# The prompt tile taken out of step with the sample tiles in a two-layer trunk kernel

## The chip, the cores and the metric

The kernel runs on one core of a Trainium2 chip. The metric is the device time of one execution in microseconds, as the median of several runs. The engines are TensorE (PE, its weight loads PEld), VectorE (DVE), ScalarE (ACT), GpSimd (POOL) and SyncE (SP). Each works through its own list of instructions in order, and they meet at semaphores only. SP issues the loads and stores, POOL issues the gathers.

## What is computed

Five tiles of 128 tokens (tile 0 is the prompt, tiles 1 to 4 the sample) go through two layers. In each layer a token mixer with three branches is followed by PEER, a mixer that looks up 128 experts for each token:

```python
def layer(x, cond, lw, rope, ctx_cache):
    sh1, sc1, g1, sh2, sc2, g2 = jnp.split(jax.nn.silu(cond) @ lw['w_mod'] + lw['b_mod'], 6, axis=-1)
    h = rmsnorm(x, lw['g_attn_norm']) * (1 + sc1) + sh1
    mix, new_ctx = branches(h, lw, rope, ctx_cache)
    x = x + g1 * mix
    h = rmsnorm(x, lw['g_ffn_norm']) * (1 + sc2) + sh2
    x = x + g2 * peer(h, lw['w_pq'], lw['peer_keys'], lw['peer_u'], lw['peer_v'])
    return x, new_ctx
...
        act = jax.nn.gelu(jnp.einsum('thkd,td->thk', u_tab[eidx], hb).astype(jnp.float32))
        return jnp.einsum('thk,thkd->td', (gate * act).astype(hb.dtype), v_tab[eidx])
```

`branches` holds the latent attention (keys of the sample and of two cached context tiles), the gated MLP over chunks and the windowed attention; their outputs are gated, merged and projected. The prompt attends to itself alone, and the sample to itself and to the cache: no sample result needs a prompt result, in either layer, nor the other way round. What binds them is the order of the program.

## The kernel before

All engines run over one list, `ITEMS`, that `schedule()` writes; each engine picks the items that it has a part in. So an item's place in the list is its place on every engine. An item is a tuple: its kind, the layer, then tile, head or chunk.

Kinds that matter here. `mod`: the conditioning vectors, 24 blocks of weights in each layer. `n1`, `hT1`: norm and transpose. `kv`, `cq`, `u`, `v`, `qc`, `kc`: the input projections (8 matmuls for a tile); `ukv` the keys and values from the latent (for seven key tiles, two of them from the cache), `uq` the queries, `vm` the chunk mixing. `sqr` sums squares on DVE, POOL turns the sum into a reciprocal root, and `ckvN`, `kaN`, `qaN`, `vN`, `kcN`, `qcN` apply it on DVE. `kaT`, `kcT`, `ckvT`, `cqT` are transposes.

A head of attention goes `s` (scores on PE, maximum on DVE, L1346; exponential on ACT, L1069), `PT` (transpose on PE, copied out by ACT, L1076), `O` on PE. With four sample tiles, two mixers and eight heads that is 64 units in a layer. `g`, `p`, `mT`, `o`, `n2`, `hT2` merge, project and norm again (`merge()`); `pq`, `sc` and `tk1` score the expert keys and take the top 16 (`route()`); `tk2`, `tkx`, `tkg` choose the 128 experts of a tile (`choose()`).

Then come the slots, 128 for each tile. For one slot POOL asks for a gather of 128 expert rows of 2048 columns (1.05 MB) into a buffer of a ring; `E` is the dot product on DVE (L1455), `Ea` three short activations on ACT (L1116 a Gelu, L1118, L1122 a diagonal), and `Emm` four 64x64 matmuls on PE (L985) that add the weighted rows into the accumulators. `Emm` stands 1.6 slots behind its `E` (`LAG`). When `Emm` is done, POOL may ask for the next gather into the buffer. The order of the gathers on POOL is one loop over all 640 slots of a layer, at the place of the first `qT`.

The list of a layer is: norm and inputs of all five tiles; attention, merge and route of the prompt; attention of the sample, with `choose` of the prompt among its units; then the 640 slots. The class `Line` places other work at positions between slots: merge and route of sample tiles 1 and 2 with tile 0's slots (positions -3 to 118), of tiles 3 and 4 with tile 1's and 2's (118 to 320), `choose` of each tile before its slots, and in layer 0 the `mod` items of layer 1 (400 to 630). Layer 1 begins when layer 0's last slot is done:

```python
        line.slots(l)
        line.spread(-3, 118, pieces(merge(l, 1) + route(l, 1, 1)))
        line.spread(140, 236, choose(l, 2))
        line.spread(118, 320, pieces(merge(l, 2) + route(l, 2)))
        line.spread(322, 372, choose(l, 3))
        if l == 0:
            line.spread(400, 630, mod_items(1))
        line.spread(390, 490, choose(l, 4))
```

Weights are loaded by SP in blocks of up to 1.05 MB into a ring of three, each when the block that lay there has been used for the last time. Blocks of the inputs are loaded once in a layer, those of merge and route once for each of the three groups (0), (1, 2), (3, 4). Six gather buffers are there when a layer's slots begin; five more become free as merge and route of the sample finish (11 from slot 320 of a layer on). PSUM's banks 0 to 3 hold the accumulators while slots run; before that, attention takes its pairs of banks from three.

## Time and profile before

| | us |
|---|---|
| three runs | 5144.47, 5150.96, 5152.95 |
| median | 5150.96 |
| span of the profiled execution | 5145.4 |

| engine | busy us | share of the span |
|---|---|---|
| PE | 3978.3 | 77% |
| DVE | 2905.9 | 56% |
| ACT | 1635.7 | 32% |
| POOL | 1556.1 | 30% |

The profile gives no time of the profiled execution other than its span; the median of the three runs is 5.6 us above it. The gathers move 1342.26 MB of 1640.19 MB, and the DMA rate is 421 GB/s in most of the slices in which slots run and under 100 GB/s while the inputs and attention run. Busy shares are means over stages with different limits, so the windows further down cut the span at the stages: the first slot's dot product starts at 729.8 us, layer 0's last at 2625.3, layer 1's first at 3298.6 and the last of all at 5134.0.

### The profile page before, as it was taken

What the parts mean: (1) busy time and instruction counts of PE and PEld (TensorE: products, weight loads), DVE (VectorE), ACT (ScalarE), POOL (GpSimd) and SP (SyncE); (2) the same over time, 40 slices, a digit from 0 to 9 for tenths busy, and PEclk for the clock granted to TensorE, in tenths of its full rate; (3) what the DMA queues carried; (4) which work ended last, traced back from release to release, by engine and by line L of the source; (5) the groups of instructions that cost most, each with busy time, mean ns of one, the idle gap of its engine ahead of it and who ended that gap; (6) DMA issues with size and microseconds to landing.
All of it is one profiled execution on the core that took longest, in us unless ns stands there. A gap on an engine that the chain in (4) does not pass through costs nothing.

```text
span 5145.4 us, 62465 instructions
## 1 busy us (share of the span) xinstructions
PE 3978.3 (77%) x20366; PEld 1626.3 (32%) x20366; DVE 2905.9 (56%) x6315; ACT 1635.7 (32%) x4867; POOL 1556.1 (30%) x1453
## 2 busy tenths in 40 slices
PE   5988899778887666666679889997788887666666
PEld 3555653332223211111134556533322232111111
DVE  3543544675666676654445434446756667766544
ACT  0211542223333333333322115422233333333333
POOL 0210012233334444343312100132333344444432
PEclk8989999988999977666779899998889998677666
DMA  7126049899999999999941260498899999999998
GB/s 281 48 78 236 7 167 399 344 339 372 421 406 409 420 421 421 421 421 421 421 183 48 99 221 1 179 398 340 341 373 421 411 409 413 421 421 421 421 421 357
DMA packets 232449, 1640.19 MB, mean 319 GB/s; under 512 B 26688, under 2 KB 28864, under 8 KB 36800
## 3 DMA queue, kind: packets, MB, share of 16 engines
q0 software_dynamic: 184320, 1342.26, 63.8%
q1 hardware_dynamic: 47808, 293.94, 15.0%
q8 instruction: 166, 2.72, 0.2%
q14 instruction: 155, 1.27, 0.1%
HBM read 1632.82 MB, written 3.28 MB: 318 GB/s over the span
## 4 chain that ended last, share of the span: by engine, by line
PE 37%; DMA 35%; DVE 17%; issue 5%; ACT 4%; DVEq 2%; POOL 1%; SPq 0%; ACTq 0%; POOLq 0%
DMA arena<-in_experts,arena 30%; PE ps L751 12%; PE ps L985 8%; DVE sq L1455 6%; DMA front<-in_experts,arena 3%; PE ps L936 3%; PE ps L961 3%; DMA arena<-in_weights 2%; PE ps L888 2%; PE ps L949 2%; PE ps L913 2%; PE ps L900 1%; ACT arena L1122 1%; DVE arena L1185 1%; DVE negm L1346 1%
## 5 line engine op out<-in xcount | busy, mean ns | idle before, releaser
L985 PE MATMUL ps<-arena 64*64 64x512 f32 x9040 | 1569.3, 777 | 828.2 <-ACT arena L1122 813.5
L724 POOL DMA_INDIRECT arena<-in_experts,arena x1130 | 1261.1, 1116 | 2774.9 <-PE ps L985 1891.6
L1455 DVE CUSTOM_DVE_ANT_0 sq<-arena 128x1024 f32<-128x1024 f32 x1130 | 1386.1, 1227 | 909.4 <-DMA arena<-in_experts,arena 831.3
L985 PEld LDWEIGHTS ps<-arena 64*64 64x64 f32 x9040 | 312.8, 156 | 1923.1 <-issue 1900.5
L1116 ACT ACTIVATE arena<-arena 128x1 f32<-128x1 f32 x1280 | 258.4, 202 | 2073.9 <-DVE arena L1455 2058.2
L751 PE MATMUL ps<-arena 128*128 128x512 f32 (+3 forms) x1920 | 819.3, 574 | 21.9 <-DMA arena<-in_weights 20.0
L1122 ACT ACTIVATE arena<-ident,arena 128x128 f32<-128x128 f32 x1280 | 513.9, 402 | 91.8 <-issue 3.4
L751 PEld LDWEIGHTS ps<-arena 128*128 128x128 f32 x1920 | 360.3, 195 | 467.5 <-issue 427.0
L1118 ACT ACTIVATE arena<-arena 128x1 f32<-128x1 f32 x1280 | 376.7, 294 | 92.1 <-issue 5.2
L961 PE MATMUL ps<-arena 128*128 128x256 f32 (+1 forms) x1536 | 349.3, 372 | 6.3 <-issue 2.3
L961 PEld LDWEIGHTS ps<-arena 128*128 128x128 f32 x1536 | 251.7, 199 | 183.4 <-issue 150.5
L985 PE MATMUL ps<-front,arena 64*64 64x512 f32 x1200 | 210.6, 776 | 110.4 <-ACT arena L1122 106.3
L1455 DVE CUSTOM_DVE_ANT_0 sq<-front,arena 128x1024 f32<-128x1024 f32 x150 | 184.0, 1227 | 107.9 <-DMA front<-in_experts,arena 96.5
L724 POOL DMA_INDIRECT front<-in_experts,arena x150 | 156.7, 1045 | 282.1 <-PE ps L985 277.2
L936 PE MATMUL ps<-arena 128*128 128x512 f32 x480 | 230.1, 609 | 0.0
L1346 DVE TENSOR_REDUCE negm<-ps 128x1 f32<-128x768 f32 (+4 forms) x160 | 118.5, 744 | 188.7 <-PE ps L888 132.1
L888 PE MATMUL ps<-arena 96*128 96x512 f32 (+7 forms) x576 | 202.1, 464 | 4.7 <-ACT arena L1058 2.4
L706 POOL TENSOR_SCALAR ss<-ss 128x1 f32<-128x1 f32 (+2 forms) x84 | 32.2, 383 | 490.6 <-DVE ss L1268 263.1
L1069 ACT ACTIVATE arena<-ps,negm 128x768 f32<-128x768 f32 (+4 forms) x160 | 116.9, 731 | 196.6 <-DVE negm L1346 196.1
L949 PE MATMUL ps<-arena 128*128 128x512 f32 x320 | 160.4, 638 | 2.3 <-issue 2.3
L1183 DVE MAX8 arena<-arena 128x8 f32<-128x128 f32 (+1 forms) x240 | 81.3, 339 | 128.0 <-ACT arena L1099 113.3
L900 PE MATMUL ps<-ident,arena 128*128 128x128 f32 x704 | 112.9, 287 | 51.7 <-ACT arena L1069 50.2
(159 smaller groups left out, 3039.4 us busy)
## 6 DMA issues: line engine op xcount, KB each, us to landing
arena<-in_weights SPq DMA_DIRECT2D x242, 1024.0 KB
arena<-in_experts,arena POOLq DMA_INDIRECT x1130
arena<-mod_rows SPq DMA_DIRECT2D x24, 512.0 KB, 7.1
arena<-in_weights SPq DMA_DIRECT2D x8, 576.0 KB
arena<-in_keysT SPq DMA_DIRECT2D x4, 1024.0 KB, 12.9
arena<-in_g_norm SPq DMA_DIRECT2D x6, 512.0 KB, 9.4
arena<-in_weights SPq DMA_DIRECT2D x4, 768.0 KB
arena<-in_weights SPq DMA_DIRECT2D x6, 512.0 KB
```

What stands on the lines that cost most here:

```text
L724: pool.indirect_dma_start(out=ring[BUF[n]], out_offset=None, in_=ins["experts"], in_offset=bass.IndirectOffsetOnAxis(ap=index(t)[:, slot:s ...
L751: last = MM(dst[:, 0:cols], lhs[:, k, :], w[:, k % 4, :], start=k == 0, stop=k == DK - 1)
L888: last = MM(dst[:, c * P:(c + n) * P + sink], q, run[0:w, g, ks[c] * P:(ks[c] + n) * P + sink], start=True, stop=not masks)
L936: last = MM(dst, oT(t)[:, 4 * (bc // 2) + k, :], w[:, k, :], start=k == 0, stop=k == 3)
L949: last = MM(dst, merged(t)[:, k * P:(k + 1) * P], w[:, k % 4, :], start=k == 0, stop=k == DK - 1)
L961: last = MM(out, w[:, q % 2 * 8 + k, :], hT_of(ts)[:, :, k, :], start=k == 0, stop=k == DK - 1)
L985: last = MM(acc[h][to:to + 64, c * 512:(c + 1) * 512], diag[n % 4][lo:lo + 64, lo:lo + 64], ring[BUF[n]][lo:lo + 64, D + c * 512:D + (c + ...
L1116: A(gel[:, c:c + 1], dots[:, c:c + 1], ACT.Gelu_apprx_tanh)
L1118: A(wts[:, c:c + 1], gel[:, c:c + 1], ACT.Copy, scale=gate(n // SLOTS % NT)[:, s:s + 1])
L1122: A(diag[n % 4], ident[:], ACT.Copy, scale=wts[:, c:c + 1]).then_inc(diag_done, 1)
L1346: V.tensor_reduce(negm[:, c:c + 1], psum(item)[:, 0:n], AX.X, ALU.max, negate=True).then_inc(max_ready, 1)
L1455: V.tensor_tensor_reduce(out=sq[:], in0=ring[BUF[n]][:, 0:D], in1=h2_of_slot(n), scale=1.0, scalar=0.0, op0=ALU.mult, op1=ALU.add, accum_o ...
```

## The change

The work on the prompt tile is shifted against that on the sample tiles. Layer 1's whole chain for the prompt (inputs, attention, merge, route: positions 412 to 560; `choose`: 561 to 598) stands among layer 0's slots of the sample, and layer 1's `mod` items move up to 322 to 410. The sample's attention in layer 0, and its norm, inputs and attention in layer 1, stand among the prompt's 128 slots (positions up to 118, together with merge and route of tiles 1 and 2). At layer 0's start, the prompt's attention is woven with `u`, `v` and `vm` of all tiles; the sample's `kv`, `kc`, `ukv` and what follows from them (`late(0)`) come after the prompt's route, woven with the prompt's `choose`. The weights of the inputs are loaded a second time where prompt and sample use them far apart: SP's list holds 281 blocks of weights instead of 260, 16.1 MB more.

Memory is laid out anew. The rows `x` of the sample tiles serve as two gather buffers for part of the time: `xst` stores them after layer 0, `xload` brings them back. Every buffer of the ring has stretches in which it is free: 4 buffers serve while the sample's attention runs, 6 or 7 in most of layer 0's tiles 1 to 4, 10 near their end, and 11 again late in layer 1. The accumulators take two banks instead of four, so that each holds both halves of the columns; attention's pairs come from two places in PSUM instead of three. POOL's gathers now stand in the list at the place where what they wait for is done, among the `sqr` items.

```diff
+def late(l):
+
+    s = [("ctx", l)]
+    s += loop(SAMPLE, lambda t: [("kv", l, t), ("sqr", l, "ckvN", t)], lambda t: ("ckvN", l, t)) + [("ckvN", l, SAMPLE[-1])]
+    s += loop(SAMPLE, lambda t: [("kc", l, t), ("sqr", l, "kcN", t)], lambda t: ("kcN", l, t)) + [("kcN", l, SAMPLE[-1])]
+    s += [("ckvT", l, SAMPLE[0])]
+    kts = SAMPLE + CTX
+    for i, k in enumerate(kts):
         s += [("ukv", l, k, 0), ("sqr", l, "kaN", k), ("ukv", l, k, 1)]
-        s += [("cqN", l, k)] if k < NT else []
-        s += [("ckvT", l, k + 1)] if k + 1 < NT else [("cqT", l, k + 1 - NT)]
-        s += [("kaN", l, k)]
-        s += [("kaT", l, k - 1)] if k else []
-        s += [("u", l, k)] if k < NT else [("uq", l, k - NT, 0), ("uq", l, k - NT, 1), ("sqr", l, "qaN", k - NT)] + ([("qaN", l, k - NT - 1)] if k > NT else [])
...
+    units = [(t, m, h) for t in tiles for m in ((1, 0) if prompt else (0, 1)) for h in range(H)]
...
+    def slots(self, l, when):
+
         n = l * NT * SLOTS
         for s in range(NT * SLOTS):
-            self.put(s, [("E", n + s)])
-            self.put(s + .4, [("Ea", n + s)])
-            self.put(s + LAG, [("Emm", n + s)])
+            self.put(when(s), [("E", n + s)])
+            self.put(when(s + .4), [("Ea", n + s)])
+            self.put(when(s + LAG), [("Emm", n + s)])
         for t in range(NT):
             end = (t + 1) * SLOTS - 1 + LAG
-            self.put(end + .1, [("ea", l, t), ("ex", l, t)])
-            after = [("sw", l, t), ("ew", l, t)] + ([("g2", l, 1)] if t == 0 else []) + ([("y", t)] if l == L - 1 else [])
-            self.put(end + 2.1, after)
...
+FRONT = 118
...
+    bare = [("u", 0, t) for t in TILES] + v_loop(0, TILES) + [("vm", 0, t) for t in TILES]
+    return s, bare
...
+    s, bare = start_items()
+    units = attention(0, (0,))
+    first = units.index(("ob", 0, 0))
+    s += weave(bare, units[:first]) + units[first:] + [("rows2", 0, 0), ("keys", 0, 0)]
+    s += merge(0, 0) + route(0, 0)
+    line = Line()
+    width = NT * SLOTS
     for l in range(L):
-        s += norm_and_inputs(l) if l else with_mods(norm_and_inputs(l), mod_items(0, (2, 3, 4, 5)))
-        s += attention(l, (0,)) + [("rows2", l, 0), ("keys", l, 0)]
-        s += merge(l, 0) + route(l, 0) + [("sink", l, 1)]
-        s += attention(l, (1, 2, 3, 4), choose(l, 0)) + [("rows2", l, 1), ("keys", l, 1), ("g2", l, 0)]
-        line = Line()
-        line.slots(l)
-        line.spread(-3, 118, pieces(merge(l, 1) + route(l, 1, 1)))
-        line.spread(140, 236, choose(l, 2))
-        line.spread(118, 320, pieces(merge(l, 2) + route(l, 2)))
-        line.spread(322, 372, choose(l, 3))
+        at = l * width
+        line.put(at - 40, [("rows1", l, 1)] if l else [])
+        front = late(l) if l == 0 else normed(l, SAMPLE) + early(l, SAMPLE) + late(l)
+        begin = at + (4 if l else 0)
         if l == 0:
-            line.spread(400, 630, mod_items(1))
-        line.spread(390, 490, choose(l, 4))
-        s += line.items()
+            line.spread(at - 14, at, weave(choose(0, 0), front))
+            front = [("constld", 1)]
+        front += attention(l, SAMPLE) + ([("consts", 1)] if l == 0 else [])
+        tail = [("rows2", l, 1), ("keys", l, 1), ("g2", l, 0)] + pieces(merge(l, 1))
+        tail.insert(50, ("xload", l, 1))
+        line.spread(begin, at + FRONT, front + tail + pieces(route(l, 1, 1)))
+        line.slots(l, lambda p, at=at: at + p)
+        second = pieces(merge(l, 2))
+        second.insert(50, ("xload", l, 2))
+        line.spread(at + 118, at + 320, second + pieces(route(l, 2)))
...
+        _take(_it, min((4, 6) if _heads else (2, 4, 6), key=lambda b: max(_used[b:b + 2])), 2)
...
+STRETCHES = [
+    [(("n1", 0, 4), None)],
+    [(("n1", 0, 4), None)],
+    [(("n1", l, 2), ("xload", l, 1)) for l in range(L)],
+    [(("n1", l, 4), ("xload", l, 2)) for l in range(L)],
+    [(("om", 0, 4, 1), ("n1", 1, 1)), (("om", 1, 4, 1), None)],
+    [(("om", 0, 4, 1), ("n1", 1, 1)), (("om", 1, 4, 1), None)],
+    [(("om", 0, 4, 1), ("n1", 1, 1)), (("om", 1, 4, 1), None)],
+    [(("pq", 0, 1, 15), ("hT1", 1, 1)), (("pq", 1, 1, 15), None)],
+    [(("pq", 0, 2, 15), ("hT1", 1, 3)), (("pq", 1, 2, 15), None)],
+    [(("tk1", 1, 0, 15, 0), ("kaT", 1, 1)), (("o", 1, 4, 1), None)],
+    [(("tk1", 1, 0, 15, 0), ("kaT", 1, 1))],
+    [(("tk1", 1, 0, 15, 0), ("kaT", 1, 1)), (("n2", 1, 4), None)],
+    [(("n2", 1, 4), None)],
+    [(("sc", 1, 2, 15), None)],
+]
...
+        ZT, W0 = 0, NT * 1792
+        HT0 = W0 + NU * UNIT
+        RK = HT0 + 4 * D
+        RS = RK + 11554
+        RB = RS + 6416
+        CH = RB + 4096
+        IG = CH + 888
+        G2 = IG + 1024
+        arena = sb("arena", [P, G2 + D])
...
+        ring = [ar(RB, 2048), ar(RB + 2048, 2048)] + [x_pair(g).rearrange("p t n -> p (t n)") for g in (1, 2)]
+        ring += [rs(2048 * r, 2048) for r in range(3)] + [ar(HT0 + 2048 * r, 2048) for r in range(2)] + [rk(2048 * r, 2048) for r in range(5)]
...
+        acc = [ps[:, h, :] for h in range(2)]
...
+                elif kind == "xst":
+                    t = item[1]
+                    sp.wait_ge(*ready("ew", 0, t))
+                    sp.dma_start(stayed[t - 1], x[:, t, :]).then_inc(x_stored[(t - 1) // 2], 16)
+                elif kind == "xload":
+                    gid = item[2]
+                    sp.wait_ge(slot_used, FINAL_IN[1 + gid, l] + 1)
                     if l:
-                        sp.wait_ge(*ready("n2", 0, NT - 1))
-                        sp.wait_ge(slot_used, max(FINAL_IN[0, 9], FINAL_IN[0, 10]) + 1)
-                    for dst, k in ((scale1, 1), (shift1, 0)):
...
+                for n in ASKED.get(item, ()):
+                    l, t, slot = n // (NT * SLOTS), n // SLOTS % NT, n % SLOTS
+                    if slot % 32 == 0:
+                        pool.wait_ge(*ready("tk2", l, t, slot // 32, 5))
+                    if SAME[n] is not None:
+                        pool.wait_ge(slot_used, SAME[n] + 1)
+                    if FIRST_IN[STRETCH[n]] == n:
+                        before = STRETCHES[BUF[n]][STRETCH[n][1]][0]
+                        pool.wait_ge(*(full if before[0] in ("pq", "o", "sc") else ready)(*before))
+                        if l and BUF[n] in (2, 3):
+                            pool.wait_ge(x_stored[BUF[n] - 2], 32)
+                    pool.indirect_dma_start(
+                        out=ring[BUF[n]], out_offset=None, in_=ins["experts"],
+                        in_offset=bass.IndirectOffsetOnAxis(ap=index(t)[:, slot:slot + 1], axis=0)
+                    ).then_inc(row_land[BUF[n]], 16)
...
+                            last = MM(acc[h][to:to + 64, :], diag[n % 4][lo:lo + 64, lo:lo + 64],
```

What the engines get to do, at three places.

ACT in layer 0's sample attention, where a sample tile's units go from the first mixer to the second (the exponential gets narrower there). L1069 and L1225 are the exponential of a head, L1076 and L1232 the copy of the transposed head, L1270 to L1276 the three activations of a slot. Before:

```order
L1069 ACTIVATE arena,rsum<-ps,negm 128x768
L1076 ACTIVATE arena<-ps 128x768
L1069 ACTIVATE arena,rsum<-ps,negm 128x513
L1076 ACTIVATE arena<-ps 128x768
L1069 ACTIVATE arena,rsum<-ps,negm 128x513
L1076 ACTIVATE arena<-ps 128x512
```

After:

```order
L1225 ACT_TABLE_LOAD
L1225 ACTIVATE arena,rsum<-ps,negm 128x768
L1232 ACTIVATE arena<-ps 128x768
L1225 ACTIVATE arena,rsum<-ps,negm 128x768
L1232 ACTIVATE arena<-ps 128x768
L1270 ACT_TABLE_LOAD
L1270 ACTIVATE arena<-arena 128x1
L1272 ACTIVATE arena<-arena 128x1
L1276 ACTIVATE arena<-ident,arena 128x128
L1225 ACT_TABLE_LOAD
L1225 ACTIVATE arena,rsum<-ps,negm 128x641
L1232 ACTIVATE arena<-ps 128x768
```

The slots' activations now stand between the heads', and each change from the Gelu to the exponential and back has an ACT_TABLE_LOAD. The list of ACT holds 240 of them, and 22 before; 97 of the 240 stand in this stretch, 72 in layer 1's sample attention, 34 in the prompt's attention of layer 1, 20 where the prompt's attention of layer 0 is woven with `u` and `v`.

DVE at the `choose` of the prompt in layer 0. L1346 is the maximum of a head; L1183 to L1190 and L1337 to L1344 are a top 16; L1162 and L1316 begin the norm of the keys. Before:

```order
L1346 TENSOR_REDUCE negm<-ps 128x1 x5
L1417 TENSOR_TENSOR arena<-arena 128x512
L1418 CAST arena<-arena 128x64
L1346 TENSOR_REDUCE negm<-ps 128x1 x2
L1183 MAX arena<-arena 128x8
L1185 MAX_INDEX arena<-arena 128x8
L1186 MATCH_REPLACE sq<-arena 128x256
L1188 MAX arena<-sq 128x8
L1190 MAX_INDEX arena<-arena,sq 128x8
L1346 TENSOR_REDUCE negm<-ps 128x1 x3
```

After:

```order
L1576 TENSOR_TENSOR arena<-arena 128x512
L1577 CAST arena<-arena 128x64
L1409 COPY arena<-arena 128x8x32
L1425 TENSOR_TENSOR sq<-arena 128x768
L1427 TENSOR_REDUCE ss<-sq 128x8
L1337 MAX arena<-arena 128x8
L1339 MAX_INDEX arena<-arena 128x8
L1340 MATCH_REPLACE sq<-arena 128x256
L1342 MAX arena<-sq 128x8
L1344 MAX_INDEX arena<-arena,sq 128x8
L1316 TENSOR_TENSOR arena<-arena,rstd 128x768
L1318 TENSOR_TENSOR arena<-arena,gains 128x768
```

The choice stood among the heads of the sample's attention; it stands among the keys' norms of the sample now, ahead of the first slot.

SP from the last merge and route of layer 0's slots on. `128x2048` is a block of 1.05 MB. Before, the first thirty are those of group 2, the 21 of 128x2048 after the bias are 21 of layer 1's 24 `mod` blocks, and what follows them is wanted after layer 0's last slot:

```order
L605 DMA arena<-in_weights 128x2048 x30
L637 DMA arena<-in_b_mod 2x12x128 x4
L605 DMA arena<-in_weights 128x2048 x8
L644 DMA mod_rows<-arena 2x4x128 x4
L605 DMA arena<-in_weights 128x2048 x13
L605 DMA arena<-in_weights 128x1152 x2
L605 DMA arena<-in_weights 128x1536
```

After, a part of the loads for the prompt in layer 1, all wanted among layer 0's slots:

```order
L747 DMA arena<-in_weights 128x1536
L747 DMA arena<-in_weights 128x2048 x3
L827 DMA out_new_mla_ckv<-arena 128x256
L828 DMA out_new_mla_krope<-arena 128x32
L747 DMA arena<-in_weights 128x1152 x2
L747 DMA arena<-in_weights 128x2048 x2
L747 DMA arena<-in_weights 128x1024 x2
L747 DMA arena<-in_weights 128x2048 x2
L747 DMA arena<-in_weights 128x1024
L747 DMA arena<-in_weights 128x2048 x2
```

These loads have moved from the time in which no slots run to the time in which gathers run.

## Rows read from the trace of the kernel before

**Rows 1.** Windows: us; busy PE, PEld, DVE, ACT, POOL; clock; DMA share; GB/s

```profile
98.00:331.00 233.00, 229.03 (x765) 131.06 (x765) 108.61 (x226) 41.56 (x80) 58.37 (x72) 1.00 0.18 61
331.00:376.00 45.00, 28.75 (x134) 20.51 (x132) 18.59 (x47) 16.42 (x57) 2.87 (x2) 0.59 0.11 37
376.00:480.00 104.00, 87.05 (x234) 42.48 (x233) 17.62 (x37) 6.41 (x11) 0.00 (x0) 0.91 0.71 252
480.00:718.00 238.00, 217.43 (x1705) 162.88 (x1705) 128.47 (x333) 119.06 (x242) 0.00 (x0) 0.99 0.10 36
718.00:962.00 244.00, 229.26 (x861) 77.71 (x859) 105.21 (x177) 64.91 (x202) 70.66 (x67) 0.98 0.98 392
962.00:1200.00 238.00, 174.89 (x880) 81.28 (x881) 178.73 (x522) 70.65 (x232) 73.06 (x66) 0.84 0.87 326
1200.00:2628.00 1428.00, 995.09 (x5568) 285.37 (x5572) 870.34 (x1786) 492.83 (x1603) 562.09 (x507) 0.80 1.00 414
2628.00:2660.00 32.00, 12.97 (x52) 8.18 (x47) 24.88 (x29) 5.28 (x6) 9.22 (x10) 0.50 0.34 113
2660.00:3770.00 1110.00, 976.76 (x4573) 522.94 (x4575) 557.32 (x1340) 318.73 (x824) 212.01 (x207) 0.92 0.53 201
3770.00:5136.00 1366.00, 980.62 (x4796) 265.71 (x4789) 854.31 (x1728) 492.40 (x1603) 561.28 (x507) 0.80 1.00 414
```

**Rows 2.** One of these windows, the slots' dot product alone (two records each)

```profile
718.00:962.00 244.00, 76.53 (x124) 0.98 0.98 392
```

**Rows 3.** A window with the slots' matmuls alone (eight records a slot)

```profile
730.00:1200.00 470.00, 153.11 (x1012) 29.57 (x1013) 0.91 0.93 360
```

**Rows 4.** ACT in order of time: start, duration, [idle before <- releaser]

```profile
4096.55 1.28 ACT L1103 ACT_TABLE_LOAD   x1
4098.37 0.31 ACT L1103 ACTIVATE arena<-arena 128x128 f32<-128x128 f32 x1 [0.54 <-DVEq L1441]
4098.70 1.28 ACT L1116 ACT_TABLE_LOAD   x1
4099.99 0.20 ACT L1116 ACTIVATE arena<-arena 128x1 f32<-128x1 f32 x1
...
4100.63 0.40 ACT L1122 ACTIVATE arena<-ident,arena 128x128 f32<-128x128 f32 x1
```

**Rows 5.** Groups in 480 to 718 us: xcount | busy, mean ns | idle

```profile
L1346 DVE TENSOR_REDUCE negm<-ps 128x1 f32<-128x768 f32 (+2 forms) x64 | 54.7, 858 | 74.0 <-PE ps L888 55.4 <-PE ps L893 16.8
L1069 ACT ACTIVATE arena<-ps,negm 128x768 f32<-128x768 f32 (+2 forms) x64 | 52.6, 822 | 86.8 <-DVE negm L1346 86.6
L1076 ACT ACTIVATE arena<-ps 128x768 f32<-128x768 f32 (+2 forms) x64 | 46.2, 723 | 0.7 <-PE ps L900 0.6
```

**Rows 6.** Groups by shape, whole span: PE's keys (L817), `kv`, `kc`

```profile
L817 PE MATMUL ps<-arena 128*128 128x512 f32 x112 | 50.5, 593 | 1.4 <-ACT arena L1019 1.4
...
L751 PE MATMUL ps<-arena 128*128 128x288 f32 x160 | 41.1, 420 | 0.9 <-DMA arena<-in_weights 0.9
...
L751 PE MATMUL ps<-arena 128*128 128x256 f32 x160 | 34.9, 379 | 0.0
```

**Rows 7.** Groups by shape, whole span: root, choice of experts, keys' norm

```profile
L708 POOL TENSOR_TENSOR rstd<-ss,mhalf 128x8 f32<-128x8 f32 x34 | 68.8, 2025 | 2.8
...
L1433 DVE TENSOR_TENSOR arena<-arena 128x512 f32<-128x512 f32 x80 | 55.5, 694 | 5.9
...
L1183 DVE MAX8 arena<-arena 128x8 f32<-128x256 f32 x80 | 34.1, 426 | 6.0
...
L1162 DVE TENSOR_TENSOR arena<-arena,rstd 128x768 f32<-128x768 f32 x24 | 23.0, 960 | 25.3 <-POOL rstd L708 24.4
...
L1173 DVE TENSOR_TENSOR sq<-arena,front 128x128 f32<-128x128 f32 x16 | 4.6, 285 | 0.0
```

**Rows 8.** DMA in 1200 to 2628 us: rate in 40 slices, bytes

```profile
GB/s 390 420 420 421 422 421 421 421 422 323 423 420 420 422 421 419 420 421 421 421 422 421 420 421 421 421 421 421 420 422 420 420 422 421 420 421 422 420 421 261
DMA packets 81483, 590.62 MB, mean 414 GB/s; under 512 B 9048, under 2 KB 9240, under 8 KB 9752
```

533 lines of the change are left out of this document (300 added, 233 removed).

## Prediction

> **What bounds the kernel now.** I cut the span into windows at the stages first, since the busy shares of the whole span mix unlike limits. [rows 1] reads as two kinds of stage. While slots run alone, DMA is the limit: in 1200 to 2628 us the DMA share is 1.00 at 414 GB/s, with PE at 995 of 1428 us and DVE at 870, and [rows 8] shows 420 to 422 GB/s in nearly every slice, those in which only seven buffers serve among them. While inputs and attention run, PE is the limit and DMA idles: PE is busy 229.03 of 233 us at the start, 217.43 of 238 in the sample's attention, and DMA's share there is 0.18 and 0.10. Between them, 718 to 962 (merge with 62 slots) is PE's with DMA at 0.98, and in 962 to 1200 (66 slots and route) DVE is the longest at 178.73 of 238. The rate of a slot alone is 1366 us / 512 = 2.67 us of DMA.
>
> So DMA stands idle for some 1000 of 5145 us, and the change fills that time with slots. But PE doesn't idle there. What can be gained is the DMA share of the PE stages; what must be paid is the slots' work on PE, DVE and ACT, and the bytes that move into the stretches where DMA is full. A slot costs DVE 76.53 / 62 = 1.24 us [rows 2] and PE 153.11 / 126.5 = 1.21 us [rows 3].
>
> **The change part by part**, in order of time, against the span of 5145.4 us.
>
> *Start and inputs.* The first 98 us stay. Of the 229 us of PE in 98 to 331 [rows 1], the sample's late inputs leave: `kv` of four tiles, 16 matmuls each of 41.1 / 160 us, 16.4; `kc` likewise from 34.9 / 160, 14; six of seven `ukv`, eight matmuls of 50.5 / 112 each, 21.6 [rows 6]; some 9 of transposes: 61. The prompt's attention comes in, 28.75 us of PE. 229 - 61 + 29 = 197, at the 0.98 busy share of that window 201, and its last units, when nothing is left to weave in, about 10: 211 instead of 233 + 45. The clock in 331 to 376 was 0.59, between the levels of 1.2 and 2.4 GHz, where PE waited in turn for ACT and DVE; woven in, I count it at full. Prompt merge and route: 104 as before.
>
> *The stretch before the first slot.* `late(0)` and the prompt's `choose` stand alone now. DVE does both. A choice is four turns of seven instructions of 0.69 and ten of about 0.42, with the small ones 10.7 us [rows 7]: 43. A key tile's norm is four instructions of 0.96, six of 0.29 and a copy, 5.9 us [rows 7]; six such and the norms of `kv` and `kc`: 45. With 7% between instructions 94; 13 for roots on POOL that nothing covers (2.03 us each, and 24 norms waited 24.4 us for it [rows 7]); 10 for the end of `choose` and the first gather: 117. Bounds: 94 if all waits are covered, 135 if each of six key tiles takes its full chain, 8.9. The first slot starts at 98 + 211 + 104 + 117 = 530 instead of 730.
>
> *Layer 0's sample attention, with 50 slots.* Alone it took 238 us, with ACT waiting 86.6 us for DVE's maximum [rows 5]. Now each unit in which a slot's `Ea` falls puts on ACT's row: exponential 0.82 and 0.1 to hand over, copy 0.72 [rows 5], `Ea` 1.04 from 4099.99 to the end of its last part, and two table loads of 1.28 [rows 4]: 5.3 us. PE's scores, DVE's maximum and ACT's exponential are one chain with two pairs of banks, so ACT rarely has work in stock; a unit without `Ea` takes 3.6. By ACT's order 97 loads are 48 units with: 48 x 5.3 + 16 x 3.55 + 14 of other copies = 325. Lower bound is PE: (217 + 48 x 1.21) / 0.96 = 287. Upper: a load as long as from 4096.55 to the exponential at 4098.37, 1.82 us [rows 4], +52. I take 1.28, since the Gelu behind the other load starts 0.01 us after its end; the 0.54 ahead of the exponential is named as a wait for DVE.
>
> The Trainium skill ("ScalarE: Activation LUTs", *What ACT_TABLE_LOAD costs*) puts a switch at some 2.7 us, a load of 1283 ns and a drain ahead of it. The trace agrees with the load and shows no drain: the second load starts 0.02 us after the activation before it ends [rows 4]. By the page, 169 switches in the two sample attentions would add an estimated 169 x 1.38 = 233 us, which is not in the sum.
>
> *Merge and route with tile 0's other slots.* Merge takes 38 slots, and 62 before, PE bound: 244 - 24 x 1.21 = 215. Route and the rest of the tile hold 40 and held 66; DVE-bound at 0.75: 238 - 26 x 1.24 / 0.75 = 195. Tile 0 together: 325 + 215 + 195 = 735, against 238 + 244 + 238 = 720 before. So the attention is not hidden: its time is spent once more, in slots that were not the limit.
>
> *Layer 0's tiles 1 to 4.* DMA bound. In come the prompt's chain of layer 1: by SP's list 16 blocks of inputs, 12.85 MB, 30 of merge and route, 31.5, and 9.4 of spills, mixing rows and keys: 53.7 MB beside 590.62 [rows 8], at 421 GB/s 128 us. PE's part there, about 250 us on top of 995, fits in 1556. Buffers are six at first: 10 us, between 0 (seven gave 421 GB/s) and the rival below. 1428 + 128 + 10 = 1566. The 34 loads of the prompt's attention are 44 us of ACT's room of 900. Covers: stores of `x` and their return are 0.5 MB each on SP, behind them stand weight blocks, and a ring of three of them (7.5 us of DMA time) covers a store; without it each of the four costs 1 to 3 us. POOL now has gathers among the roots: a gather that waits for a slot's matmuls holds up the root behind it. `Emm` stands before it in PE's list, so 0 to 2 us a time, taken as 0 here.
>
> *Layer 1's tile 0.* Four slots and the norm as in 2628 to 2660: 28. Early inputs of four tiles with 20 slots: PE's 229 less the 61 and some 37 of the prompt's own, (131 + 20 x 1.21) / 0.96 = 162. Late inputs: 30 for `kv` and `kc`, 8 for their last norms, 6 x 8.9 for the keys, 11 for their slots: 102. Attention with 35 slots and 72 loads: 36 x 5.3 + 28 x 3.55 + 14 = 304 (272 if PE sets it). Merge with 26 slots 200, route and tail with 32 182, worked out as in layer 0. Sum 978, against 32 + 1110 = 1142 before, which held the prompt's chain too.
>
> *The rest.* 512 slots with the same loads, 1366 + 3 for the reload of `x` [rows 1], and 9.4 behind 5136.
>
> **Sum:** 98 + 211 + 104 + 117 = 530; 530 + 735 + 1566 + 978 + 1369 + 9.4 = 5187 of span. The median of the runs lies 5.6 above the span shown: 5193. Against before, the end of tile 0 in layer 0 comes 65 us later (530 + 735 against 1200), tiles 1 to 4 take 138 longer, layer 1's tile 0 164 less, and the reload 3: 42 slower, 0.8%. The PE stages hold slots now, but their own work grows by what the slots put on PE, ACT and DVE there, and the bytes of the moved weights come on top where DMA is full.
>
> **Rivals.** *Hidden loads (faster).* In the sample's attention alone ACT waits 86.6 us in 64 units for the maximum [rows 5]. If the table loads fall into these waits (a load runs before the data are there), and each attention runs at PE's bound, layer 0's loses 38 us and layer 1's 32; if the late inputs run at DVE's own busy time, both stretches lose another 24 each: 118 less, 5075. For it: the load at 4096.55 was over 0.54 us before its data came [rows 4]. Against: the load for the exponential can start only behind the `Ea` in ACT's row, which itself waits for the dot product on DVE, and ACT's own work with the loads, 119 + 50 x 1.04 + 97 x 1.28 = 295 us, is longer than PE's 275. It decides from 52 us on: layer 0's attention at most 300 us and layer 1's at most 280. Chance 0.27.
>
> *Longer switches.* If each costs 1.82 us, as far as the row ahead of the exponential goes [rows 4], 0.54 x 169 = 91 more: 5284. Against: the row names DVE. Chance 0.09. By the figure of the Trainium skill ("ScalarE: Activation LUTs", the section named above) it would be an estimated 5426.
>
> *Starved gathers.* Six and seven buffers beside woven matmuls and weights give only the 392 GB/s of 718 to 962 [rows 1] in tiles 1 to 4: (590.62 + 53.7) / 0.392 = 1644 instead of 1566: 78 more, 5271. For it: a buffer stays taken while its matmuls wait behind other work on PE, and that window had six. Against: PE was 0.94 busy there, and would be 0.80 here. Chance 0.11.
>
> *Not as the text says.* Something in the new order holds the slots that I priced at nothing: a root behind a gather, accumulators of both halves in one bank, a load of SP behind the wait for `x`. At 2 us for each of some 50 places, 100 more: 5293. Chance 0.06.
>
> **How the numbers follow.** The forecast itself has 0.47, with a range of its own from 5135 to 5255: the attention's 287 and the late stretch's 94 below, half of the longer bounds above. A measurement of this kernel can tell about 0.2% from no change, 10 us: below 5141 is faster, above 5161 slower. Faster: the first rival's 0.27 and 0.05 of the forecast's lower end, 0.32. The same: 0.09, from the forecast's. Slower: 0.33 of the forecast and 0.26 of the other three, 0.59. The range goes from 5055, a little beyond the first rival, to 5300, beyond the others.
>
> **What would show it.** In the profile after: the first slot's dot product at about 530 (below 505: the late stretch is covered better than I say), that of slot 128 at 1265, the last of layer 0 at about 2830, that of slot 128 of layer 1 at 3810. Table loads in the sample's attentions with ACT busy for 0.9 of the time say that the loads are the bound; ACT with long waits for the maximum and PE at 0.96 say that the first rival holds. In tiles 1 to 4 slices at 420 GB/s bear the byte count out, 390 the starved gathers. A mean of the load above 1.3 us, or gaps behind it that no other engine explains, speak for the longer switch. Wrong altogether would be the forecast if PE stayed busy above 0.95 from the first slot of each layer to the end of route, or if the gathers in the mixed stretches held up attention rather than fill its gaps.

## The result: slower by 4%, and the profile after

The changed kernel takes 5355.28 us (median of 4 runs, 5340.31 to 5363.13), the kernel before 5149.41 in the same comparison: a ratio of 1.0395, 95% interval 1.0376 to 1.0414. The forecast was 5193 with a range that ended at 5300. The direction was as forecast, the size was not: 206 us slower instead of 42.

The windows of the trace after, cut at its own stages (columns as in [rows 1]: us; busy PE, PEld, DVE, ACT, POOL; clock; DMA share; GB/s):

```profile
98.00:313.00 215.00, 197.74 (x677) 108.09 (x679) 81.57 (x168) 59.85 (x114) 39.49 (x44) 0.94 0.19 68
313.00:417.00 104.00, 85.86 (x212) 40.28 (x213) 18.68 (x35) 6.82 (x10) 0.00 (x0) 0.91 0.72 263
417.00:572.00 155.00, 107.51 (x528) 80.27 (x528) 112.40 (x361) 29.79 (x73) 24.75 (x32) 0.84 0.30 107
572.00:919.00 347.00, 278.28 (x1791) 163.51 (x1789) 121.11 (x187) 273.96 (x449) 48.88 (x48) 0.86 0.44 148
919.00:1146.00 227.00, 210.75 (x728) 80.50 (x728) 80.86 (x144) 47.33 (x135) 40.37 (x40) 0.96 0.82 308
1146.00:1345.00 199.00, 144.38 (x671) 77.82 (x669) 142.16 (x459) 49.11 (x157) 42.14 (x41) 0.83 0.69 247
1345.00:2951.00 1606.00, 1150.04 (x6303) 388.27 (x6307) 981.53 (x2126) 566.47 (x1745) 591.84 (x529) 0.83 0.99 403
2953.00:3141.00 188.00, 160.90 (x541) 69.00 (x542) 92.56 (x157) 39.16 (x105) 66.16 (x62) 0.90 0.51 187
3141.00:3249.00 108.00, 87.46 (x404) 53.66 (x402) 72.92 (x158) 28.52 (x73) 35.16 (x39) 0.92 0.43 151
3249.00:3575.00 326.00, 262.35 (x1686) 160.77 (x1687) 103.30 (x156) 231.66 (x383) 34.21 (x35) 0.86 0.33 111
3575.00:3972.00 397.00, 325.89 (x1240) 153.96 (x1238) 199.09 (x562) 78.41 (x233) 61.41 (x60) 0.90 0.68 248
3972.00:5345.00 1373.00, 989.38 (x4802) 266.12 (x4800) 854.67 (x1731) 493.82 (x1603) 560.73 (x507) 0.79 1.00 412
```

In order: inputs with the prompt's attention woven in; the prompt's merge; its route, `late(0)` and `choose`; the sample's attention with 50 slots; merge with 38; route with 40; tiles 1 to 4 of layer 0; then layer 1: norm and early inputs, `late(1)`, the sample's attention with 35 slots, merge and route, and the 512 slots of tiles 1 to 4.

Against [rows 1]: the last row is as before (from the dot product of slot 128 to the last one 1368 us, and 1364 before). The two attention rows stand out. PE is busy 278.28 of 347 us and 262.35 of 326, against 217.43 of 238 before, and ACT, which had half of its time free, is busy 273.96 of 347. Tiles 1 to 4 run at 403 GB/s and not at 414 to 421. The first slot's dot product starts at 572.6 us, that of slot 128 at 1345.6, layer 0's last at 2950.4, and slot 128 of layer 1 at 3971.5; 530, 1265, 2830 and 3810 were forecast.

The page has the span and the table loads (count | busy us, mean ns | idle before them):

```profile
span 5351.3 us, 62667 instructions
...
L1225 ACT ACT_TABLE_LOAD x110 | 141.1, 1283 | 1.9
L1270 ACT ACT_TABLE_LOAD x110 | 141.1, 1283 | 1.9
```

A load takes 1.283 us, and the engine stands idle for 1.9 us ahead of all 110 of a kind together. So on ACT a load takes its own length and nothing more, and the rival of the longer switch falls. The drain that the Trainium skill ("ScalarE: Activation LUTs", *What ACT_TABLE_LOAD costs*) adds to a load is shown by no run here: in the rows that follow, 0.02 us stand empty ahead of the load at 703.79 and 0.02 us behind it.

One unit of heads in layer 0's sample attention, ACT's rows in order of time (start, duration, [idle before <- releaser]):

```profile
701.44 1.28 ACT L1270 ACT_TABLE_LOAD   x1
702.74 0.20 ACT L1270 ACTIVATE arena<-arena 128x1 f32<-128x1 f32 x1
703.01 0.29 ACT L1272 ACTIVATE arena<-arena 128x1 f32<-128x1 f32 x1
703.37 0.40 ACT L1276 ACTIVATE arena<-ident,arena 128x128 f32<-128x128 f32 x1
703.79 1.28 ACT L1225 ACT_TABLE_LOAD   x1
705.09 0.80 ACT L1225 ACTIVATE arena<-ps,negm 128x641 f32<-128x641 f32 x1
...
710.34 0.79 ACT L1225 ACTIVATE arena<-ps,negm 128x641 f32<-128x641 f32 x1
```

and PE's scores for the next head there:

```profile
706.02 1.01 PE L1049 MATMUL ps<-arena 65*128 65x384 f32 x2 [2.06 <-ACT arena L1225]
```

The slot's three activations, 702.74 to 703.77, have a load of 1.28 us on either side. The second load holds up the exponential until 705.09, and PE's next scores wait 2.06 us for that exponential. From exponential to exponential (705.09 to 710.34) it is 5.25 us, the forecast's 5.3 for a unit with a slot, and ACT is busy for 5.06 of it: in such a unit ACT's own row is the limit. That term was right. What was wrong is shown by the experiments and by the other units of this trace.

### The profile page after: what moved, and what is told of

It is laid out like the page before. It is cut to its first block, busy times and chain, and to the rows that moved or that the text cites. A ratio compares the mean times of both kernels' runs of the same rounds, so it can differ in the third digit from the quotient of the medians.

```text
span 5351.3 us, 62667 instructions
## 1 busy us (share of the span) xinstructions
PE 4048.2 (76%) x20334; PEld 1671.0 (31%) x20334; DVE 2900.7 (54%) x6321; ACT 1912.8 (36%) x5085; POOL 1554.9 (29%) x1453
## 3 DMA queue, kind: packets, MB, share of 16 engines
q14 instruction: 157, 1.28, 0.1%
## 4 chain that ended last, share of the span: by engine, by line
PE 33%; DMA 30%; DVE 19%; ACT 8%; issue 5%; DVEq 2%; ACTq 1%; POOL 1%; SPq 0%; POOLq 0%
DMA arena<-in_experts,arena 26%; PE ps L910 11%; PE ps L1146 9%; DVE sq L1614 7%; DMA arena<-in_weights 3%; PE ps L1097 3%; PE ps L1049 2%; PE ps L1122 2%; PE ps L1110 2%; ACT L1270 1%; PE ps L1074 1%; ACT arena L1225 1%; ACT arena L1272 1%; ACT arena L1276 1%; DVE arena L1339 1%
## 5 line engine op out<-in xcount | busy, mean ns | idle before, releaser
L1146 PE MATMUL ps<-arena 64*64 64x512 f32 x9488 | 1627.3, 767 | 865.0 <-ACT arena L1276 848.5
L883 POOL DMA_INDIRECT arena<-in_experts,arena x1186 | 1310.4, 1105 | 2614.2 <-PE ps L1146 2519.3
L1614 DVE CUSTOM_DVE_ANT_0 sq<-arena 128x1024 f32<-128x1024 f32 x1186 | 1453.7, 1226 | 830.9 <-DMA arena<-in_experts,arena 745.9
L1270 ACT ACTIVATE arena<-arena 128x1 f32<-128x1 f32 x1280 | 258.2, 202 | 2041.8 <-DVE arena L1614 2040.0
L910 PE MATMUL ps<-arena 128*128 128x512 f32 (+3 forms) x1920 | 832.5, 580 | 41.2 <-DMA arena<-in_weights 40.6
L1276 ACT ACTIVATE arena<-ident,arena 128x128 f32<-128x128 f32 x1280 | 515.0, 402 | 99.0 <-PE ps L1146 7.8
L910 PEld LDWEIGHTS ps<-arena 128*128 128x128 f32 x1920 | 360.6, 196 | 507.4 <-issue 468.4
L1503 DVE TENSOR_REDUCE negm<-ps 128x1 f32<-128x768 f32 (+4 forms) x160 | 119.1, 745 | 498.2 <-PE ps L1049 408.9
L1122 PEld LDWEIGHTS ps<-arena 128*128 128x128 f32 x1536 | 263.3, 205 | 184.8 <-issue 154.3
L1049 PE MATMUL ps<-arena 96*128 96x512 f32 (+7 forms) x576 | 227.3, 510 | 96.4 <-ACT arena L1225 91.9
L883 POOL DMA_INDIRECT x<-in_experts,arena x94 | 99.2, 1055 | 490.9 <-PE ps L1146 487.4
L1049 PEld LDWEIGHTS ps<-arena 65*128 65x128 f32 (+1 forms) x576 | 101.6, 211 | 219.1 <-ACT arena L1225 129.8
L1225 ACT ACTIVATE arena<-ps,negm 128x768 f32<-128x768 f32 (+4 forms) x160 | 116.9, 731 | 144.1 <-DVE negm L1503 143.0
L1337 DVE MAX8 arena<-arena 128x8 f32<-128x128 f32 (+1 forms) x240 | 81.5, 340 | 120.8 <-ACT arena L1255 100.3
```

The lines of the kernel that those rows point to most:

```text
L883: pool.indirect_dma_start(out=ring[BUF[n]], out_offset=None, in_=ins["experts"], in_offset=bass.IndirectOffsetOnAxis(ap=index(t)[:, slot:s ...
L910: last = MM(dst[:, 0:cols], lhs[:, k, :], w[:, k % 4, :], start=k == 0, stop=k == DK - 1)
L1049: last = MM(dst[:, c * P:(c + n) * P + sink], q, run[0:w, g, key_at(ks[c]) * P:(key_at(ks[c]) + n) * P + sink], start=True, stop=not masks)
L1122: last = MM(out, w[:, q % 2 * 8 + k, :], hT_of(ts)[:, :, k, :], start=k == 0, stop=k == DK - 1)
L1146: last = MM(acc[h][to:to + 64, :], diag[n % 4][lo:lo + 64, lo:lo + 64], ring[BUF[n]][lo:lo + 64, D + c * 512:D + (c + 1) * 512], start=s = ...
L1225: out(A(pb(t, j)[:, 0:n], src[:, 0:n], ACT.Exp, bias=negm[:, c:c + 1], accum_out=rsum[:, c:c + 1]))
```

## Experiments

The measure for attention is the time from the first to the last maximum of the 64 sample units on DVE (L1346 before, L1503 after). The text on record with each run has a theory 1 and a theory 2, or what both expect.

### The table loads

```diff
-                    A(gel[:, c:c + 1], dots[:, c:c + 1], ACT.Gelu_apprx_tanh)
+                    A(gel[:, c:c + 1], dots[:, c:c + 1], ACT.Tanh)
```

> The changed kernel with the slots' Gelu replaced by a Tanh, which needs the same table as the attention's exponential; this changes what is computed. ACT's list holds 25 table loads instead of 240. Theory 1 (the loads stand in the row of ACT on which each head waits): the 50 slots of layer 0's sample attention take 255 to 290 us instead of 346, the 35 of layer 1's 240 to 275 instead of 326, and the whole 110 to 200 us less, 5155 to 5245. Theory 2 (two pairs of banks and the slots' own work set the pace, and the loads fall into waits): both stretches keep their length within 15 us each, and the whole is above 5315.

> The kernel before with the same replacement of the slots' Gelu by a Tanh; this changes what is computed. 5 table loads instead of 22. Both theories expect the time of before within 0.2%, 5139 to 5160; if it is faster by more, the Tanh itself or the choice's exponentials have a part in what the other run shows.

Measured: 5201.18 us in the changed kernel (1.0104 of before, 1.0087 to 1.0121), 154 less, and 5147.69 in the kernel before (0.9998, 0.9988 to 1.0007). So the Tanh itself is worth nothing, and the loads are worth 154 us: theory 1. Both kernels leave out the Gelu and compute something else. The two attention windows of the changed kernel with Tanh, and between them its tiles 1 to 4 of layer 0:

```profile
567.00:844.00 277.00, 242.98 (x1793) 144.74 (x1796) 120.39 (x186) 149.06 (x356) 51.13 (x48) 0.97 0.55 185
1266.00:2855.00 1589.00, 1145.61 (x6301) 386.92 (x6293) 981.37 (x2124) 517.10 (x1705) 591.53 (x529) 0.84 0.99 407
3154.00:3422.00 268.00, 228.60 (x1686) 142.47 (x1685) 102.09 (x155) 137.20 (x312) 34.28 (x35) 0.97 0.39 134
```

ACT's busy time fell from 273.96 to 149.06 us, and the windows from 347 to 277 and from 326 to 268. Tiles 1 to 4, in which the loads of the prompt's attention stood, fell from 1605 to 1589. But 277 us is not the 238 that this window had before, of which 33 were the prompt's route. With the loads gone, the attention still is slow, and the kernel is still slower than before.

### Two pairs of banks

The kernel before, with attention's pairs taken from two places instead of three and no slots among the heads:

```diff
-        _take(_it, min((4, 6) if _open else (2, 4, 6), key=lambda b: max(_used[b:b + 2])), 2)
+        _take(_it, min((4, 6) if _open or _k in ("qT", "s", "PT", "ob", "rT") else (2, 4, 6), key=lambda b: max(_used[b:b + 2])), 2)
```

> The kernel before with attention's banks of PSUM taken from two pairs instead of three. Theory 1 (two pairs are enough, the table loads alone make the attention slow): the sample's attentions keep their length within 5 us, the whole is 5140 to 5165. Theory 2 (two pairs bring the scores of the next head too late): 0.3 to 0.6 us for each of 128 units and some for the prompt's, 40 to 90 us more, 5190 to 5240.

Measured: 5307.10 us, 1.0305 of before (1.0288 to 1.0323). That is 157 us more: theory 2's mechanism, at about twice its price. Its two attention windows:

```profile
524.00:794.00 270.00, 215.94 (x1405) 153.40 (x1404) 102.88 (x207) 109.66 (x206) 0.00 (x0) 0.86 0.00 1
3171.00:3436.00 265.00, 209.76 (x1402) 148.41 (x1401) 102.62 (x206) 109.67 (x206) 0.00 (x0) 0.88 0.00 1
```

Why, from the rows of one unit with two pairs; ACT's exponential (L1069), then PE's scores (L888), then DVE's maximum (L1346):

```profile
601.02 0.90 ACT L1069 ACTIVATE arena<-ps,negm 128x768 f32<-128x768 f32 x1 [1.69 <-DVE negm L1346]
...
604.66 0.90 ACT L1069 ACTIVATE arena<-ps,negm 128x768 f32<-128x768 f32 x1 [1.94 <-DVE negm L1346]
```

```profile
602.07 1.56 PE L888 MATMUL ps<-arena 96*128 96x512 f32 x4 [1.42 <-ACT arena L1069]
...
605.70 1.56 PE L888 MATMUL ps<-arena 96*128 96x512 f32 x4
```

```profile
603.66 0.96 DVE L1346 TENSOR_REDUCE negm<-ps 128x1 f32<-128x768 f32 x1 [2.67 <-PE ps L888]
```

They form a ring: the exponential frees the pair at about 602.0, the scores run from 602.07, the maximum from 603.66, the next exponential from 604.66, 3.64 us after the last. The scores of a head start only when the exponential of the head before has ended. In the kernel before, PE's scores and ACT's exponential in the same stretch:

```profile
605.67 0.81 PE L888 MATMUL ps<-arena 65*128 65x384 f32 x2
```

```profile
606.19 0.80 ACT L1069 ACTIVATE arena<-ps,negm 128x641 f32<-128x641 f32 x1 [2.15 <-DVE negm L1346]
```

The scores of the next head start at 605.67, before the exponential at 606.19. The third pair is what allows it. The groups of the two-pair run show the same over the attention (xcount | busy, mean ns | idle <- releaser):

```profile
L888 PE MATMUL ps<-arena 96*128 96x256 f32 (+6 forms) x256 | 105.5, 530 | 45.1 <-ACT arena L1069 43.7 <-ACT arena L1058 1.2
...
L1346 DVE TENSOR_REDUCE negm<-ps 128x1 f32<-128x768 f32 (+2 forms) x64 | 54.8, 858 | 146.2 <-PE ps L888 109.6 <-PE ps L893 36.0
...
L1069 ACT ACTIVATE arena<-ps,negm 128x768 f32<-128x768 f32 (+2 forms) x64 | 52.6, 823 | 151.5 <-DVE negm L1346 151.5
```

PE's scores wait 43.7 us for the exponential where they waited for none, DVE waits 146.2 us instead of 74.0 and ACT 151.5 instead of 86.6 [rows 5].

Units of the sample's attention, from the first maximum to the last:

| kernel | pairs | slots | loads | layer 0, us | layer 1, us |
|---|---|---|---|---|---|
| before | 3 | 0 | 0 | 193.9 | 199.3 |
| before with two pairs | 2 | 0 | 0 | 268.6 | 264.1 |
| after with Tanh | 2 | 50, 35 | 0 | 275.5 | 266.9 |
| after | 2 | 50, 35 | 97, 72 | 344.5 | 322.1 |

Read down, layer 0: the third pair is worth 75 us, the slots 7, the loads 69. In layer 1: 65, 3 and 55. Of the two-pair run's 157 us, 140 are these two stretches. These are steps in one order; the loads with three pairs were not measured. And the 7 and 3 are net figures, not the price of the slots alone: the first two rows have the prompt's choice among their heads, some 40 us of work on DVE, the last two do not; and with slots and no loads TensorE's clock was 0.97, without slots 0.86, so the slots' matmuls were paid for in part by a faster clock. What cost in the changed kernel is the two pairs, which make room for the slots' accumulators, and the loads.

### The halves of the change

Layer 1's half alone (layer 0's attention ahead of the slots, with three pairs):

```diff
-            line.spread(at - 14, at, weave(choose(0, 0), front))
-            front = [("constld", 1)]
-        front += attention(l, SAMPLE) + ([("consts", 1)] if l == 0 else [])
+            line.spread(at - 14, at - 10, front)
+            line.spread(at - 9, at, weave(choose(0, 0), [("constld", 1)] + attention(l, SAMPLE) + [("consts", 1)]))
+            front = []
+        else:
+            front += attention(l, SAMPLE)
...
-        _take(_it, min((4, 6) if _heads else (2, 4, 6), key=lambda b: max(_used[b:b + 2])), 2)
+        _take(_it, min((4, 6) if _heads and not _alone else (2, 4, 6), key=lambda b: max(_used[b:b + 2])), 2)
...
```

> Layer 1's half of the change alone: layer 0's sample attention stands ahead of the first slot again, with the prompt's choice among its units and three pairs of banks; all else as in the changed kernel. Theory 1 (the two halves add, each is slower by itself, the table loads and the two pairs of banks cost in each): tile 0 of layer 0 ends at 1200 to 1240 us instead of 1345, the rest as in the changed kernel, and the whole is 5205 to 5250. Theory 2 (layer 0's half is the whole loss): 5130 to 5160.

Layer 0's half, the prompt's chain of layer 1 behind the last slot, at 645 to 660, and its choice behind it (layer 1's own positions shift by thirty):

```diff
-        at = l * width
-        line.put(at - 40, [("rows1", l, 1)] if l else [])
+        at = l * width + 30 * l
+        line.put(at - 9.5, [("rows1", l, 1)] if l else [])
...
-            line.spread(at + 412, at + 560, prompt_inputs(1) + attention(1, (0,)) + [("rows2", 1, 0), ("keys", 1, 0)] + pieces(merge(1, 0) + route(1, 0)))
-            line.spread(at + 561, at + 598, choose(1, 0))
+            line.spread(at + 645, at + 660, prompt_inputs(1) + attention(1, (0,)) + [("rows2", 1, 0), ("keys", 1, 0)] + pieces(merge(1, 0) + route(1, 0)))
+            line.spread(at + 661, at + 664, choose(1, 0))
```

> Layer 0's half of the change, with the prompt's chain of layer 1 (inputs, attention, merge, route, choice) behind layer 0's last slot instead of among the slots; layer 1's sample attention still among its first slots. Theory 1 (what the chain gains by lying under slots it gives back there, in bytes and in waits of the gathers): tiles 1 to 4 of layer 0 take 1425 to 1460 us instead of 1605, the chain stands alone for 170 to 220, and the whole is 5340 to 5400. Theory 2 (the shift of the chain is the part that gains): above 5420.

Measured: 5209.80 us for layer 1's half (1.0117, 1.0100 to 1.0134) and 5474.92 for layer 0's (1.0637, 1.0616 to 1.0658). The windows of layer 1's half, tiles 1 to 4 of layer 0, and from its last slot to the end of tile 0 in layer 1:

```profile
1210.00:2815.00 1605.00, 1155.89 (x6303) 391.73 (x6299) 980.72 (x2124) 565.69 (x1743) 589.14 (x529) 0.83 0.99 403
2815.00:3832.00 1017.00, 838.39 (x3876) 439.35 (x3868) 467.77 (x1032) 378.47 (x794) 197.47 (x195) 0.89 0.51 184
```

and of layer 0's half, tiles 1 to 4 and the prompt's chain alone:

```profile
1348.00:2781.00 1433.00, 1019.13 (x5560) 285.89 (x5555) 868.26 (x1783) 492.28 (x1600) 544.61 (x507) 0.78 1.00 414
2781.00:3081.00 300.00, 196.20 (x763) 115.73 (x763) 118.88 (x349) 40.85 (x117) 18.87 (x25) 0.79 0.57 206
```

Layer 1's half is theory 1's: layer 0's half costs 145 us, layer 1's 63. In the traces, tile 0 of layer 0 ends at 1209.7 us instead of 1345.6. The first maximum of the sample's attention stands at 544.0 instead of 573.9, since the choice no longer stands alone ahead of it; the attention takes 183.9 us by the maxima instead of 344.5; and of these 30 and 161 us, 55 are given back behind the attention, where more slots are left to do. So 30 of the 145 us are not the attention's at all.

The other run missed theory 1's range, and its time is in theory 2's (above 5420): tiles 1 to 4 take 1433 us as said, 172 less than with the chain, but the chain standing alone takes 300 us, not 170 to 220, with PE busy 196 of them. In that order nothing lies beside it. So the move of the chain gains by itself, about 128 us of the 300 against this order. Against the kernel before it gains less, as the next run shows; there the chain's inputs shared their weights with the sample's and the choice lay among the sample's heads, which no run takes apart.

### Only the chain moved

The sample's attention ahead of the first slot in both layers, with three pairs (`_alone` marks it); the chain stays under layer 0's slots:

```diff
...
-        front += attention(l, SAMPLE) + ([("consts", 1)] if l == 0 else [])
...
+            line.spread(at - 6.9, at - 3.1, front + attention(l, SAMPLE))
...
-        _take(_it, min((4, 6) if _heads else (2, 4, 6), key=lambda b: max(_used[b:b + 2])), 2)
+        _take(_it, min((4, 6) if _heads and not _alone else (2, 4, 6), key=lambda b: max(_used[b:b + 2])), 2)
...
```

> Only the prompt's chain of layer 1 stays moved: in both layers the sample's attention stands ahead of the first slot, with three pairs of banks (in layer 1 as well now); the chain lies under layer 0's slots as in the changed kernel. 74 table loads. Theory 1 (the slots in attention are what loses: two pairs of banks and the table loads; the chain's move itself gains what it took alone, some 220 us, less some 150 of bytes and waits): layer 1's stretch from layer 0's last slot to the end of tile 0 takes 890 to 950 us instead of 1015 in the run of layer 1's half and 1145 in the kernel before, and the whole is 5090 to 5150. Theory 2 (the slots in attention cost nothing net, since they take the slots' time out of merge and route): 5190 to 5240, as in the run of layer 1's half.

Measured: 5128.67 us, 0.9961 of before (0.9946 to 0.9977), so it is faster than before, as theory 1 has it. The same two windows as for layer 1's half, and layer 1's sample attention:

```profile
1217.00:2822.00 1605.00, 1156.68 (x6303) 390.75 (x6299) 980.62 (x2124) 565.95 (x1744) 588.95 (x525) 0.83 0.99 403
2822.00:3765.00 943.00, 810.42 (x3873) 418.47 (x3871) 471.55 (x1032) 289.34 (x724) 200.76 (x199) 0.91 0.52 198
3082.00:3268.00 186.00, 179.81 (x1418) 129.79 (x1419) 62.97 (x85) 109.34 (x207) 0.00 (x0) 0.99 0.00 1
```

Layer 1's stretch is 943 us, against 1017 with the slots in attention and 1145 before; its sample attention takes 183.9 us by the maxima, with PE busy 180 of 186 us: with three pairs and neither slots nor a choice among the heads, it is PE's again. Tiles 1 to 4 take 1605 in both, 180 more than before. So the 206 us divide, by the medians, into layer 0's half 145 (5355.28 - 5209.80), the slots in layer 1's early inputs and attention 81 (5209.80 - 5128.67), and the move of the chain, with what else is left of the change, -21 (against 5149.72, the kernel before in that comparison). Three such differences add up by themselves; each is a measured step, taken in this order only.

### What tiles 1 to 4 lose

The prompt's mixing rows, loaded earlier:

```diff
-    s = [("rows1", l, 0)] + normed(l, (0,))
+    s = normed(l, (0,))
...
+            line.put(at + 390, [("rows1", 1, 0)])
```

> The changed kernel with the loads of the prompt's mixing rows for layer 1 placed at position 390 of layer 0's slots, and not at 412 directly ahead of the norm that reads them. In the changed kernel DVE waits 17.1 us for these rows at 2207.6 and every engine behind it with the gathers. Theory 1 (this wait empties the DMA queue, and what is lost there is not caught up since DMA is the limit of the stretch): 13 to 19 us less, about 5339. Theory 2 (the gathers that come later find a freer queue and catch up): within 5 us of 5355.

In the changed kernel, DVE ahead of the prompt's norm, and POOL's gathers at the same time:

```profile
2207.59 0.08 DVE L1421 DVE_READ_ACCUMULATOR2_ANT ss<- 128x1 f32 x1
2224.74 1.23 DVE L1438 SCALAR_TENSOR_TENSOR arena<-arena 128x1024 f32<-128x1024 f32 x1 [17.07 <-DMA arena<-in_g_norm]
```

```profile
2208.80 1.01 POOL L883 DMA_INDIRECT arena<-in_experts,arena  x1 [0.19 <-issue]
2232.93 1.58 POOL L883 DMA_INDIRECT arena<-in_experts,arena  x1 [23.12 <-PE ps L1146]
```

DVE stands 17.07 us for the norm's weights that come with the rows, PE and ACT stand behind it, and POOL's gather waits 23.12 us for a buffer. Measured: 5341.80 us, 1.0367 (1.0350 to 1.0384). That is 13.5 us less, with an interval that overlaps the changed kernel's; in the trace, slots 412 to 639 take 735.5 us instead of 745.4, but layer 1's tile 0, which the edit leaves as it was, is 9 us shorter as well. It points to theory 1, that much of the wait is lost for good; how much is open.

The bytes:

```diff
+LIGHT = (PLACE[("sqr", 1, "n1", 0)], PLACE[("tk1", 1, 0, 15, 0)])
...
+                few = 64 if LIGHT[0] <= FIRST_USE[LOADS[n]] <= LIGHT[1] else size
-                sp.dma_start(wring[SPACE[n]][:, 0:size], src).then_inc(w_land[SPACE[n]], 16)
+                sp.dma_start(wring[SPACE[n]][:, 0:few], src[:, 0:few]).then_inc(w_land[SPACE[n]], 16)
```

> The changed kernel, but of the weight blocks that the prompt's chain of layer 1 uses among layer 0's slots only the first 64 columns are loaded, some 43 MB left out; what is computed from them is wrong. Theory 1 (the bytes at 421 GB/s set the time of that stretch): 95 to 110 us less, about 5250. Theory 2 (waits of the gathers behind the woven work set it, six or seven buffers): 20 to 60 less, about 5315, with DMA under 0.95 in the stretch of slots 412 to 560.

Measured: 5301.68 us, 1.0300 (1.0280 to 1.0321), 54 us less and not 105. Slots 412 to 560 in the changed kernel and in this one:

```profile
2205.00:2747.00 542.00, 390.19 (x1942) 148.11 (x1939) 282.34 (x591) 208.63 (x593) 179.06 (x165) 0.85 0.95 380
```

```profile
2200.00:2699.00 499.00, 386.23 (x1943) 147.30 (x1939) 282.96 (x593) 207.72 (x593) 171.68 (x165) 0.86 0.87 328
```

With the bytes left out, DMA falls to 0.87 and the stretch to 499 us from 542; it took 412 before the change. That is theory 2's: a third of the excess of 130 us goes with the bytes, while the 43 MB at 421 GB/s would have been 102 us. DVE's dot products wait 22 us for their gathers here, and 106 in the changed kernel, so the bytes no longer hold them up. With Tanh the same stretch takes 524 us, and with early rows 533, so table loads and the wait for the rows are a part of the rest; that what remains are waits of the gathers for buffers behind the woven chain is argued, not taken apart by a run.

### A version that is faster than both

Three kernels, from the one with only layer 1's half or the one with only the chain moved. A Gelu without its table for the slots that stand among heads: DVE halves the dot product and works out the inner polynomial, ACT takes the Tanh.

```diff
+                    if n in MIXED:
+                        A(gel[:, c:c + 1], dots[:, c:c + 1], ACT.Tanh, scale=inner[:, c:c + 1])
+                        A(wg[:, c:c + 1], dots[:, c:c + 1], ACT.Copy, scale=g1)
+                        act.drain()
+                        A(wts[:, c:c + 1], gel[:, c:c + 1], ACT.Identity, scale=wg[:, c:c + 1], bias=wg[:, c:c + 1])
...
+                        y, p = dots[:, n % 16:n % 16 + 1], inner[:, n % 16:n % 16 + 1]
+                        TT(p, y, y, ALU.mult)
+                        dve.drain()
+                        TS(p, p, 0.285419265090401, 1.5957691216057308, ALU.mult, ALU.add)
```

> Layer 1's half alone as in the other run, with the mixing rows loaded at position 390 and, for slots whose activations stand among attention heads, the Gelu worked out with a Tanh (its inner polynomial by two short operations on DVE), so that ACT keeps the exponential's table: 44 loads instead of 144. The result is the reference's. Theory 1: against the run of layer 1's half without this 40 to 80 us less, 5135 to 5190. Theory 2 (two pairs of banks set the pace of that attention with or without loads): at most 20 less, 5190 to 5230.

> The same with the mixing rows loaded at position 390 and the Gelu by Tanh for the slots that stand among the prompt's heads; 44 table loads. Theory 1 (the wait for the rows and the loads cost here what they did in the changed kernel): 15 to 30 us below the run without them, 5065 to 5130. Theory 2 (in a stretch bound by DMA they are caught up): within 8 us of it.

The last also spreads the chain over 412 to 596, and moves its choice:

```diff
-            line.spread(at + 412, at + 560, prompt_inputs(1) + attention(1, (0,)) + [("rows2", 1, 0), ("keys", 1, 0)] + pieces(merge(1, 0) + route(1, 0)))
-            line.spread(at + 561, at + 598, choose(1, 0))
+            line.spread(at + 412, at + 596, prompt_inputs(1) + attention(1, (0,)) + [("rows2", 1, 0), ("keys", 1, 0)] + pieces(merge(1, 0) + route(1, 0)))
+            line.spread(at + 597, at + 634, choose(1, 0))
```

> The same as the run before it, with the prompt's chain spread over positions 412 to 596 instead of 560 and its choice over 597 to 634. Theory 1 (gathers wait in that stretch because the woven work stands too dense on PE and ACT): 5 to 20 us less than the run before it. Theory 2 (the bytes set the stretch): within 5 us of it.

| kernel | median us | against before | 95% interval |
|---|---|---|---|
| layer 1's half, Tanh, early rows | 5137.18 | 0.9982 | 0.9971 to 0.9992 |
| only the chain | 5128.67 | 0.9961 | 0.9946 to 0.9977 |
| only the chain, Tanh, early rows | 5120.58 | 0.9948 | 0.9930 to 0.9966 |
| the same, chain spread | 5112.12 | 0.9925 | 0.9908 to 0.9942 |

With Tanh and early rows, layer 1's half falls by 73 us, within theory 1's range; its attention in layer 1 takes 264.8 us by the maxima, about as long as two pairs take without slots. On the chain alone, early rows and Tanh are worth 8 us by the medians, theory 2's bound. But in the traces, layer 0's slots 128 to 639, where both act, fall from 1604.7 to 1582.7 us, as they do in layer 1's half (1604.4 to 1581.3), which is theory 1's. The trace without them is of the slowest of its five runs, 18 us above their median, so between the two theories this stays open. The spread is worth 8.5 by the medians, but 4 in the trace (slots 412 to 639: 712.1 us instead of 716.5), so its size is open. The last kernel in slots 412 to 560 and in 560 to the last of layer 0:

```profile
2084.00:2566.00 482.00, 351.89 (x1623) 114.28 (x1623) 269.67 (x541) 179.16 (x565) 180.78 (x161) 0.86 0.99 406
2566.00:2796.00 230.00, 159.94 (x944) 61.76 (x937) 165.22 (x410) 80.58 (x275) 88.75 (x79) 0.76 0.97 398
```

406 GB/s where the changed kernel has 380; as a part of the chain now comes behind slot 560, the two stretches together are the fairer measure, 712 us against 745. This is the fastest of all kernels here, 0.75% under the kernel before and 4.5% under the changed one.

## Why the prediction was wrong in size

Of the 164 us by which the span was missed (5351.3 against 5187), 38 lie in the stretch before the first slot, 22 in layer 0's attention, 16 in its merge and route, 40 in tiles 1 to 4 and 43 in layer 1's tile 0, of which its attention is 22. The steps that failed are three: a stage was read with the work of another in it, the copies between heads were given their own time and not a turn in the ring, and waits among the slots of tiles 1 to 4 were put at nothing or too low. The terms against the kernel before had the right signs: the end of tile 0 in layer 0 came 145 us later (65 forecast), tiles 1 to 4 took 180 more (138), layer 1's tile 0 took 124 less (164).

**Start and inputs** (211 forecast): 215. Right, the woven attention of the prompt included.

**The stretch before the first slot** (117): 155. The step that failed is the reading of stages. The window 376 to 480 was taken for the prompt's merge and route, the window 480 to 718 for the sample's attention alone; but most of the route ran in the latter. Its group of matmuls on PE in that window of before, and in 417 to 480 us of after (xcount | busy, mean ns | idle):

```profile
L961 PE MATMUL ps<-arena 128*128 128x128 f32 x215 | 27.6, 281 | 1.9
```

```profile
L1122 PE MATMUL ps<-arena 128*128 128x128 f32 x246 | 32.9, 289 | 2.0
```

The work of the first row was booked in a stretch in which I then counted by units of heads, and got lost; in the trace after it stands ahead of the first slot, 32.9 us of PE. It also made the "lower bound by PE", 287, too high: with Tanh, the window takes 277.

**Layer 0's sample attention** (325): 347. Both lengths of a unit were right. In the trace after, 33 units with a slot and nothing else take 5.34 us on average (5.3 forecast), and 16 units without a slot 3.70 (put at 3.55 and at 3.6, without a row that gives it). The step that failed is the 14 us for all other copies. The 14 units that also pass a transpose of queries or a tile's results take 7.8 us each, 35 us more in all than as many units of 5.3. The two-pair run shows why, in the unit from 541.34 to 547.87 us:

```profile
542.38 1.06 PE L860 MATMUL ps<-ident,arena 128*64 128x128 f32 x8 [1.42 <-ACT arena L1069]
...
545.28 1.56 PE L888 MATMUL ps<-arena 96*128 96x512 f32 x4
```

The transpose of the queries (L860) waits for the exponential, as the scores (L888) do elsewhere, and the scores come behind it: 6.53 us instead of 3.64. What passes through the two pairs costs a turn in the ring and not only its own time. Nor did the prediction have a term for the loss of the third pair: with the route's 33 us in it, the attention before was read as 238 us, 3.7 a unit, as long as a unit with two pairs; by the maxima it was 193.9 / 63 = 3.08, and 268.6 / 63 = 4.26 with two pairs.

**Merge and route** (215, 195): 227 and 199. Near; merge is PE's, as said, at 0.93 busy.

**Tiles 1 to 4** (1566): 1606. The bytes were right: 647.87 MB, 644 were forecast. The rate was not: I took 10 us for fewer buffers, and put the starved gathers at a chance of 0.11 with 78 us. It came to 42: 1606 less 647.87 / 0.421 = 1539 for the bytes, less the 25 that the stretch before lost in the same way (1428 against 590.62 / 0.421). More than half of that is two things that I had put at nothing: the 34 table loads of the prompt's attention, which were to fit into ACT's room (1589 us with Tanh), and the wait for the rows, 17 us at one place. With both taken away the slots 128 to 639 are 23 us shorter in the traces. The rest is not taken apart.

**Layer 1's tile 0** (978): 1021. Norm and early inputs 188 against 190, `late` 108 against 102, attention 326 against 304, merge and route 397 against 382. In the attention, 25 units with a slot alone take 5.36 us, 24 with nothing 3.81, and the 14 that also pass other copies 6.9.

**The rest** (1369): 1368.

**Rivals.** Hidden loads, at 0.27, was wrong: the loads cost 154 us of 215 x 1.283 = 276 us of ACT's time, more than half. Longer switches was wrong: 1.283 us each. Starved gathers can have had 42 of their 78 us at most, and some 20 without the loads and the rows, on top of the forecast rather than in its place. That several terms could each be 20 to 40 us short in the same direction was not among the cases, so the range stopped at 5300.

ACT at 0.9 of its time was to show the loads as the bound, long waits for the maximum with PE at 0.96 the first rival. The trace has neither: ACT is busy 0.79 of the window and PE 0.80. The window is a mean over unlike units. In the 33 with a slot alone ACT stands idle for 0.34 us of 5.34, so its row with the loads is the bound there; in the 16 without, ACT stands idle for 2.2 us of 3.70, and the ring is.

The point on which the sign was argued held: the attention's time was spent once more, in slots that were not the limit. Attention, merge and route of layer 0 with tile 0's slots took 773 us, against 720 before, 33 of them the prompt's route.

## What to carry to other kernels

Before work is put among the units of another chain, look at what the chain itself has to give up for it: here a third pair of banks, which had kept scores, maximum and exponential from becoming a ring, was worth as much as the 97 table loads. An activation that needs another table than its neighbours is priced at up to two loads for every place where they alternate (154 of 276 us of loads told here); here it could be written with a function of the neighbour's table. And stages are to be cut at the first and last instruction of a group, not at a round time: the group that crosses the cut is the one that gets lost.

## What was not expected of the hardware

TensorE's granted clock was 0.99 in the sample's attention before [rows 1], and 0.86 and 0.88 in the two-pair run, 0.86 in the changed kernel, between its two levels of 1.2 and 2.4 GHz, where PE waits a little in every unit for ACT. The kernel before in that attention, and its scores:

```profile
517.00:712.00 195.00, 178.42 (x1401) 129.10 (x1400) 102.53 (x206) 107.94 (x206) 0.00 (x0) 0.99 0.00 1
```

```profile
L888 PE MATMUL ps<-arena 96*128 96x256 f32 (+6 forms) x256 | 89.3, 463 | 1.2 <-ACT arena L1058 1.2
```

The same scores took 530 ns each instead of 463 in the group, and PE's busy time in that attention rose from 178.42 us (x1401) to 215.94 (x1405). Where slots filled the waits and no table load stood in the way, the clock was 0.97 in the same attention. So of the 75 us by which PE's stretch grew with two pairs, 37.5 are slower matmuls and the other half idle time: looking for idle time alone shows half of it. How much shorter the ring would be at the full clock was not measured.
